# Two-layer gated trunk: x loaded first, shift and scale by contraction chunk, the other modulation groups in the merge

**Trace summary.** The page is one execution under the profiler, slowest core; times in us unless marked ns, Lnnn a source line. Parts: engine busy times, 40 slices in busy tenths (PEclk is TensorE's granted clock), DMA queues, the critical chain, the costliest instruction groups (busy, mean ns, idle before and its releaser), DMA issues.

```text
span 1744.7 us, 28313 instructions; the slowest of 8 cores (1738.5 to 1744.7 us)
## 1 busy us (share of the span) xinstructions
PE 1560.9 (89%) x8769; PEld 777.6 (45%) x8928; DVE 901.4 (52%) x1650; ACT 694.6 (40%) x1591; POOL 287.9 (17%) x343
## 2 busy tenths in 40 slices
PE   2349999999887999999985899999988999999996
PEld 1124444555543444444443444445554444444443
DVE  0186665566642344444488765556664344444455
ACT  0283442666731222222287334156673322222244
POOL 2000000133401110100053000013341101000035
PEclk8559999999998999999997899999998999999999
DMA  9980131200198515503295213030006505053055
GB/s 141 204 175 2 26 52 15 35 1 2 29 132 108 61 19 68 61 1 50 59 243 178 43 26 52 1 49 1 1 3 96 61 1 61 1 61 50 1 201 198
DMA packets 104804, 112.01 MB, mean 64 GB/s; under 512 B 8842, under 2 KB 93322, under 8 KB 104656
## 3 DMA queue, kind: packets, MB, share of 16 engines
q0 software_dynamic: 84528, 61.18, 27.4%
q1 hardware_dynamic: 20132, 49.02, 8.6%
HBM read 151.59 MB, written 19.78 MB: 98 GB/s over the span
## 4 chain that ended last, share of the span: by engine, by line
PE 77%; DVE 7%; issue 5%; ACT 4%; DMA 4%; another core or an unknown queue 1%; POOL 1%; DVEq 0%; ACTq 0%; POOLq 0%
PE bank L348 70%; DMA arena<-ada_w 4%; PE bank L579 2%; DVE arena L1052 1%; DVE arena L967 1%; PE bank L556 1%; PE bank L558 1%; DVE arena L971 1%; PE bank L564 1%; ACT arena L678 1%; PE bank L593 1%; PE bank L639 1%; ACT arena L738 1%; DVE arena L1231 0%
## 5 line engine op out<-in xcount | busy, mean ns | idle before, releaser
L348 PE MATMUL bank<-arena 128*128 128x512 bf16 (+2 forms) x7137 | 1405.7, 354 | 63.4 <-DMA arena<-ada_w 45.5
L348 PEld LDWEIGHTS bank<-arena 128*128 128x128 bf16 (+2 forms) x7296 | 638.8, 99 | 784.8 <-issue 110.5
L1196 DVE TENSOR_TENSOR arena<-bank,arena 128x512 f32<-128x512 f32 (+1 forms) x240 | 142.9, 599 | 317.2 <-PE bank L348 311.5
L856 ACT ACTIVATE arena<-bank 128x512 f32<-128x512 f32 (+1 forms) x240 | 125.2, 523 | 440.0 <-DVE arena L1203 215.8
L1312 POOL TENSOR_SCALAR arena<-arena 128x256 bf16<-128x256 f32 x120 | 110.0, 932 | 43.8 <-DVE arena L1152 43.8
L1364 POOL TENSOR_TENSOR arena<-arena 128x1024 f32<-128x1024 f32 (+1 forms) x34 | 80.0, 2352 | 153.4 <-DVE arena L1236 131.2
L1096 DVE TENSOR_TENSOR arena<-arena,bank 128x512 bf16<-128x512 bf16 (+1 forms) x80 | 46.1, 594 | 81.1 <-ACT bank L762 81.1
L762 ACT ACTIVATE bank<-bank 128x512 f32<-128x512 f32 (+1 forms) x80 | 39.5, 508 | 100.1 <-PE bank L348 100.1
L423 PE MATMUL bank<-arena 128*128 128x128 bf16 (+1 forms) x272 | 28.6, 270 | 56.2 <-ACT arena L694 48.7
L1287 POOL DMA_DIRECT2D arena<-w_in x22 | 19.4, 886 | 345.1 <-PE bank L348 212.7
L1170 DVE SCALAR_TENSOR_TENSOR arena<-bank,arena 128x256 bf16<-128x256 f32 (+1 forms) x136 | 56.4, 478 | 29.9 <-ACT arena L817 27.0
(11 more groups left out here) (124 smaller groups left out, 1287.7 us busy)
## 6 DMA issues: line engine op xcount, KB each, us to landing
arena<-w_in POOLq DMA_DIRECT2D x22, 1024.0 KB, 18.0
arena<-xin SPq DMA_DIRECT2D x32, 512.0 KB, 12.7
arena<-ada_w POOLq DMA_DIRECT2D x12, 1024.0 KB, 26.5
arena<-w_in POOLq DMA_DIRECT2D x24, 512.0 KB, 14.9
x1s<-arena SPq DMA_DIRECT2D x16, 512.0 KB, 13.3
arena<-x1s SPq DMA_DIRECT2D x16, 512.0 KB, 5.8
y<-arena SPq DMA_DIRECT2D x16, 512.0 KB, 4.0
arena<-w_oc POOLq DMA_DIRECT2D x8, 512.0 KB, 8.9
```

What stands on the lines that cost most here:

```text
L348: ins = pe.matmul(out, lhsT=lhs(k), rhs=rhs(k), start=(k == 0), stop=(k == n - 1))
L856: act.activation(out=gsg[i][:, 0:Wd], in_=banks[bank("M.g", l, dm, bi, i)][:, 0:Wd], func=AF.Sigmoid).then_inc(*ev("act_M", "M.sig", l, dm ...
L1196: dve.tensor_tensor(out=t_, in0=p, in1=gsg[i][:, 0:Wd], op=ALU.mult).then_inc(*ev("dve_M", "M.mul", l, dm, bi, i))
```

**Old kernel.**

| what | value |
|---|---|
| time, median of 3 runs | 1747.2 us (1745.81 to 1748.0) |
| the profiled execution's own time | 1746.22 us |
| its span on the slowest core | 1744.7 us |
| PE busy | 1560.9 us (89%) |
| DVE busy | 901.4 us (52%) |
| ACT busy | 694.6 us (40%) |
| mean granted TensorE clock, core 0 | 0.946 |
| TensorE at work (PE), 0 to 160 us | 70.8 us |
| DMA moved over the span | 112.01 MB, mean 64 GB/s |

**Reference program.**

```python
shift, scale, gate = split(silu(c) @ W_ada + b_ada)        # W_ada: 1024 x 3072
h = rmsnorm(x, pre_g) * (1 + scale) + shift
a, g_a, u, v_b, g_b, q, k, v_c, g_c, z_lr, g_m = split_cols(h @ W_in)
y_a = pool_mixer(a) * silu(g_a)
y_b = sgu_mixer(u, v_b) * silu(g_b)
y_c = rmsnorm(gla_scan(q, k, v_c, ...), gla_g) * silu(g_c)
m = sum_i sigmoid(g_m[i]) * (y_i @ W_o[i])
x = x + gate * rmsnorm(m @ W_out, post_g)
```

**Modification.** Layer 0's first four modulation groups (shift and scale) are loaded as eight chunks of 128 rows x 2048 columns, into eight buffers, once x tile 3 has landed. Eight tiles of x are requested ahead of them, normalised without waiting for the modulation, transposed and written raw to hT; the modulation is then applied in place, a block at a time. The other nine tiles are handled inside A, whose block order changes. The last two groups of layer 0 and all six of layer 1 are computed in layer 0's merge, one behind each output block of 128 features (dm), with the weights as the stationary operand. The bias and gains arrive as columns through one transpose, and part of the small setup moves into B.

```diff
-    for c in range(6):
-        w(0, ("ada", c), c * K8, K8)
-    w(0, "a", 0 * K8, K8, ("ada.full", 0, 0))
-    w(0, "ga", 1 * K8, K8, ("ada.full", 0, 1))
+    w(0, "a", 0 * K8, K8, ("adaw", 4))
+    w(0, "ga", 1 * K8, K8)
...
-    w(1, ("ada", 0), 5 * K8, K8, ("C.full.q", 0, 19))
...
-    w(0, ("m", 0), 0, 20480, ("ada.full", 1, 5), ("ada.full", 1, 2), ("ada.full", 1, 3))
+    w(0, ("m", 0), 0, 20480, ("C.full.k", 0, 19), ("C.full.v", 0, 16, 1))
...
+    w(0, ("ada", 4), -1, K8, ("C.full.y", 0, 16), ("C.sq", 0, 16, 3))
+    w(0, ("ada", 5), -1, K8, ("adac.full", 0))
     w(0, ("m", 2), 0, 20480, ("M.full.p", 0, 1, 4, 2))
+    w(1, ("ada", 0), -1, K8, ("adac.full", 1))
+    w(1, ("ada", 1), -1, K8, ("adac.full", 2))
...
+        adach = [r([128, 2048], BF16) for _ in range(8)]
...
+        XSEQ = (0, 1, 2, 3, 4, 5, 6, 7, 8, 9, 10, 11, 16, 12, 13, 14, 15)
+        ADAC = ((0, 4), (0, 5), (1, 0), (1, 1), (1, 2), (1, 3), (1, 4), (1, 5))
-        AORD = (0, 4, 1, 2, 3)
+        AORD = (0, 1, 2, 4, 3)
...
+        def pe_head(pe):
+            pe.wait_ge(*at("identb"))
+            pe.wait_ge(*at("scT"))
+            for t in range(4):
+                pe_x0(pe, t)
+            ab = [fill(pe, "main", ("ada", 0, cg), ("ada.row", cg)) for cg in range(4)]
+            for c in range(8):
+                pe.wait_ge(*at("adaw", c))
+                for cg in range(4):
+                    ins = pe.matmul(banks[ab[cg]][0:2, :], lhsT=scT[:, c, :], rhs=adach[c][:, cg * 512:(cg + 1) * 512],
+                                    start=(c == 0), stop=(c == 7))
...
+                if c < 4:
+                    pe_x0(pe, 4 + c)
...
+        def pe_late(pe, it):
+            for t in {5: (8, 9, 10, 11), 8: (16, 12, 13, 14), 9: (15,)}.get(it, ()):
+                pe_x0(pe, t)
+
+        def pe_adac(pe, i):
+            l, cg = ADAC[i]
+            pe.wait_ge(*at("w", l, ("ada", cg)))
+            wv = W[l, ("ada", cg)]
+            b = fill(pe, "main", ("adac", i), ("adac.add", i))
+            for j in range(4):
+                ins = mm8(pe, banks[b][:, 2 * j:2 * j + 2], lambda k: wv[:, k, j * 128:(j + 1) * 128],
+                          lambda k: scT[:, k, :])
+            ins.then_inc(*ev("pe_ada", "adac.full", i))
...
+        def dve_x0_mod(dve, bi):
...
+            for k in range(8):
+                dve.tensor_scalar(out=hT[:, k, c0:c0 + Wd], in0=hT[:, k, c0:c0 + Wd], scalar1=modcs[0][:, 8 + k, sq:sq + 1],
+                                  scalar2=modcs[0][:, k, sq:sq + 1], op0=ALU.mult, op1=ALU.add).then_inc(
+                    *ev("dve_P0", "P0.hT", 0, tl[-1]))
...
+        def dve_late(dve, it):
+            for t in {5: (8, 9, 10, 11), 8: (16, 12, 13, 14), 9: (15,)}.get(it, ()):
+                dve_x0_xn(dve, t)
+            for bi in {7: (2,), 10: (4,), 11: (3,)}.get(it, ()):
+                dve_x0_mod(dve, bi)
...
+                if l == 0 and it == 1:
+                    load_to(0, "vb")
+                if l == 0 and it == 8:
+                    load_to(0, "q")
...
+            for c in range(8):
+                if c == 0:
+                    pool.wait_ge(*at("x", 0, 3))
+                pool.dma_start(out=adach[c], in_=ada_w[0][c * 128:(c + 1) * 128, 0:2048]).then_inc(
+                    *evd("adaw%d" % c, "adaw", c))
...
+            load_to(0, "ga")
             pool_small(pool, 0)
-            load_to(0, "q")
...
+            for t in range(8):
+                sp_x0(sp, t)
+            for t in XLATE[0:4]:
+                sp_x0(sp, t)
             sp_small(sp, 0)
...
```

More of the change, by code:

```diff
@@ L210, in emit_program @@
         scT = rc([128, 8, 2], BF16)
+        adcs = [rc([128, 40], F32) for _ in range(2)]
+        smask = rc([128, 512], BF16)
         pool_wb = rc([128, 4, 128], BF16)
@@ L224, in emit_program @@
         crow = Region(arena, SC_O, EX_O)([2, 1024], F32)
[L225 to L235, removed]
+        stgs = [Region(arena, SC_O + 4096, EX_O)([128, 4, 128], F32), Region(arena, MT_O + 24576, CO_O)([128, 4, 128], F32)]
+        r = Region(arena, YC_O, MT_O)
+        modr = r([2, 2048], F32)
+        adr = [r([40, 128], F32) for _ in range(2)]
+        r = Region(arena, YC_O + 4 * NT * 2, MT_O)
         xt = [r([128, 1024], F32) for _ in range(8)]
-        xnb0 = [r([128, 1024], BF16) for _ in range(2)]
-        tmod0 = r([128, 8, 128], F32)
+        xnb0 = [r([128, 1024], BF16) for _ in range(4)]
         junk0 = r([128, 1024], BF16)
-        st00 = [r([128, 4], F32) for _ in range(4)]
+        ssx = r([128, 17], F32)
+        rsx = r([128, 17], F32)
+        r = Region(arena, MT_O, CO_O)
+        adach = [r([128, 2048], BF16) for _ in range(8)]
         r = Region(arena, MT_O, CO_O)
@@ L387, in pe_setup @@
             ins.then_inc(*ev("pe_setup", "crow.full"))
+            pe.wait_ge(*at("adr"))
+            b = fill(pe, "main", ("adr",), ("adc",))
+            for l in range(DEPTH):
+                ins = pe.transpose(out=banks[b][:, l * 64:l * 64 + 40], in_=adr[l], identity=ident_f[0:40, 0:40])
+            ins.then_inc(*ev("pe_setup", "adr.full"))
         def pe_small(pe, l):
@@ L394, in pe_small @@
             ins.then_inc(*ev("pe_setup", "WT.full", l))
-        def pe_ada(pe, l):
-            pe.wait_ge(*at("scT"))
[L398 to L412, removed]
-                                   identity=ident_f[0:2, 0:2])
-            ins.then_inc(*ev("pe_ada", "cols.full", l, j0))
+        def pe_x0(pe, t):
+            c0, R = TILES[t]
+            pe.wait_ge(*at("P0.xn", 0, t))
+            b = fill(pe, "main", ("tp", 0, t), ("P0.raw", 0, t))
+            pv = pbf(b).rearrange("p (k t) -> p k t", t=128)
+            for k in range(8):
+                ins = pe.transpose(out=pv[:, k, 0:R], in_=xnb0[xslot(t)][0:R, k * 128:(k + 1) * 128],
+                                   identity=ident_b[0:R, 0:R])
+            ins.then_inc(*ev("pe_P0", "P0.full", 0, t))
@@ new lines, in pe_head @@
+        def pe_head(pe):
+            pe.wait_ge(*at("identb"))
+            pe.wait_ge(*at("scT"))
+            for t in range(4):
[6 more added lines that the diff above has]
+                                    start=(c == 0), stop=(c == 7))
+                    if c == 7:
+                        ins.then_inc(*ev("pe_ada", "ada.full", 0, cg))
+                if c < 4:
+                    pe_x0(pe, 4 + c)
+            pe.wait_ge(*at("ada.row", 1))
+            pe.wait_ge(*at("ada.row", 3))
+            b = fill(pe, "main", ("cols",), ("modc", 0, 0))
+            for j in range(16):
+                ins = pe.transpose(out=banks[b][:, 2 * j:2 * j + 2], in_=modr[0:2, j * 128:(j + 1) * 128],
+                                   identity=ident_f[0:2, 0:2])
+            ins.then_inc(*ev("pe_ada", "cols.full"))
@@ L453, in pe_A @@
                         *ev("pe_A", "A.full.g", l, it))
+                    if l == 0:
+                        pe_late(pe, it)
                 elif it < 18:
@@ L483, in pe_B @@
                     pe_A_y(pe, l, 18 + t)
+                if t == 2 and l == 0:
+                    pe_small(pe, 0)
             pe.wait_ge(*at("WT", l))
@@ L623, in pe_M @@
                             *ev("pe_M", "M.full.p", l, dm, bi, i))
+                if l == 0:
+                    pe_adac(pe, dm)
         def pe_O(pe, l):
@@ L650, in pe_program @@
             pe_setup(pe)
[L651 to L655, removed]
+            pe_head(pe)
             for l in range(DEPTH):
@@ L666, in act_setup, with act_x0_sq @@
             act.activation(out=crow, in_=crow, func=AF.Silu).then_inc(*ev("act_setup", "crow.silu"))
+            act.wait_ge(*at("ones"))
+        def act_x0_sq(act, t):
+            R = TILES[t][1]
+            act.wait_ge(*at("x", 0, t))
+            if XSEQ.index(t) >= 1:
+                act.wait_ge(*at("P0.sq", 0, XSEQ[XSEQ.index(t) - 1]))
+            act.activation(out=junk0[0:R, :], in_=xt[XSEQ.index(t) % 8][0:R, :], func=AF.Square,
+                           accum_out=ssx[0:R, t:t + 1]).then_inc(*ev("act_P0", "P0.sq", 0, t))
@@ new lines, in act_x0_rstd @@
+        def act_x0_rstd(act, t0, t1, R):
+            act.wait_ge(*at("P0.sq", 0, max(range(t0, t1), key=XSEQ.index)))
+            act.activation(out=rsx[0:R, t0:t1], in_=ssx[0:R, t0:t1], func=AF.Ln, bias=epsc[0:R, :], scale=1.0 / D).then_inc(
+                *ev("act_P0", "P0.ln", 0, t0))
+            act.wait_ge(*at("P0.ln", 0, t0))
+            act.activation(out=rsx[0:R, t0:t1], in_=rsx[0:R, t0:t1], func=AF.Exp, scale=-0.5).then_inc(
+                *ev("act_P0", "P0.rstd", 0, t0))
+            for t in range(t0, t1):
+                table[("P0.rstd", 0, t)] = table[("P0.rstd", 0, t0)]
@@ new lines, in act_x0_raw, with act_head @@
+        def act_x0_raw(act, t):
+            c0, R = TILES[t]
+            act.wait_ge(*at("P0.full", 0, t))
+            act.activation(out=hT[:, :, c0:c0 + R], in_=pbf(bank("tp", 0, t)).rearrange("p (k t) -> p k t", t=128)[:, :, 0:R],
```

(132 more changed lines are left out.)

47 lines of the change are left out of this document (17 added, 30 removed).

**Outcome.** Change in run time: -3.0%.

The changed kernel takes 1693.64 us (median of 4 runs, 1691.83 to 1695.31) against 1746.51 us before, a ratio of 0.9696 (95% interval 0.9679 to 0.9713): 53 us faster. The profiled execution took 1695.31 us, its slowest core spans 1693.8 us. So the two traces are 50.9 us apart (spans of 1744.7 and 1693.8 us), the medians 53. Time and range fell as forecast, but two terms of the sum did not. Some executions of these kernels are slower, with a lower granted clock on the cores of one die; the ratios leave them out, and they move no median given here by more than 0.7 us.

The account below looks back on a forecast made before the run. The prediction took the tensor engine to be idle for want of data, not speed, where the change acts. From 1747.2 us it subtracted 48 for the head and 8 for the merge, giving 1691 us, range 1673 to 1711.

Parts of the forecast that it names:

- 48 us in the head: Head: branch A starts 64 us earlier, less 5 us of transposes and about 11 us of stalls given back within A.
- 8 us in the merge: Merge: 28.7 us of layer 1's modulation goes, about 20 us of column groups with hand-overs comes in; net 8.
- The step from 127.6 to about 63 us: Head: with x loaded first, branch A's matmuls start near 63 us instead of 127.6, 64 us earlier.
- Start of A: Head: last modulation load near 54 us, about 9 us of work behind it, so branch A starts near 63.
- Given back inside A: Branch A: nine late tiles' transposes cost 5 us, stalls of the tensor engine on vector and scalar engines about 11 us.
- its way to a loss: GpSimd's in-order queue delivers weights late in A and four merge places; 15 us in each gives 1751; slower: 0.03.
- Removed from G: Layer 1's modulation, from 517.5 to 543.5 us, goes, with slower matmuls at the lowered clock: 28.7 us in all.
- plain waiting for weights: Layer 1's modulation before the change, 517.5 to 543.5 us: 15.5 us of it was said to be waiting for weights.
- Eight modulation groups in the merge: Merge: eight column groups of 32 weight loads with two-column matmuls, 2.3 us each, about 20 us with hand-overs, no wait expected.
- x goes first: Head: x is requested ahead of the modulation weights, four tiles landing near 16 us, so branch A starts 64 us earlier.

**Why the prediction hit the time with two terms wrong.**

**What was forecast and what came.** The forecast was 1691 us, from a gain of 48 us in the head and 8 us in the merge. The changed kernel took 1693.6. The traces show 25.5 us in the head (end of A at 176.8 instead of 202.3 us) and about 24 us in G and the merge. The one was 22.5 us too high, the other 16 too low, and the sum hides both. The step from 127.6 to about 63 us was well founded; that the whole came within 3 us is luck.

**Start of A: right.** A's first matmul was forecast near 63 us instead of 127.6, and measured at 66.3, 61.3 us earlier.

**Given back inside A: the first step that failed.** The prediction gave 16 us, transposes of the late tiles and stalls on the vector and scalar engines. It was 35.8, since A ends only 25.5 us earlier. The late work was sized about right, at 19: 6.6 us of transposes, 8.7 us of waits, most of them on the scaling, the copy and the modulation, and 3.8 us that A's own matmuls were busy longer, at a mean granted clock of 0.83 instead of 0.92 (windows of the traces, 66.2 to 177.1 and 127.6 to 202.6 us). What the sum lacked is a wait of 16.8 us, from 70 to 87 us, for ga, the weights of A's gate (13 to 18 us on the eight cores). The prediction followed the modulation's loads to their landing and stopped there; A needs two more loads of 1 MB each, queued behind them. It named late branch weights only as its way to a loss, 15 us in each of four places, and put nothing for them into the sum. The trace has this for the wait of one core:

```profile
70.00:80.00 10.00, 0.00 (x0) 0.00 (x0) 2.18 (x4) 0.53 (x1) 1.21 (x3) 0.50 0.99 189
```

(A stretch's row: length, busy us of PE, PEld, DVE, ACT and POOL, granted clock, share of the DMA engines, GB/s. TensorE does nothing while the channels are full.) With the last five tiles of x held back until those weights had landed, the wait was 8.6 us and the time 1687.4 instead of 1693.6: x and weights share the channels. The Trainium skill, "DMA: Bandwidth & Descriptors", section "Issuing engines are not separate DMA queues", says that transfers run on the same 16 engines and interleave, whoever starts them. The trace agrees: with SyncE's loads of x held back, GpSimd's load of ga landed at 77.1 instead of 86.4 us, though it had been requested only 1.6 us earlier. What the other half of the wait comes from is open.

**Removed from G: right in its sum.** Taking layer 1's modulation out of G was to bring 28.7 us, and from the end of C to the end of G the changed kernel needs 29.9 us less. The 15.5 us of "plain waiting for weights" within the forecast were misread: they are the landing of the last load in the chain of waits. TensorE worked on other groups meanwhile and waited for weights 5.9 us in two waits; of the 26.0 us it was busy for 15.1. The timeline of the kernel before has both waits:

```profile
531.45 3.57 PE L348 MATMUL bank<-arena 128*2 128x512 bf16 x8 [3.46 <-DMA arena<-ada_w]
537.50 2.34 PE L348 MATMUL bank<-arena 128*2 128x512 bf16 x8 [2.48 <-DMA arena<-ada_w]
```

With layer 1's modulation alone put back between the halves of G, but in its new form, the kernel took 1711.8 us, 18 us more (14.7 us in the traces). So the larger part is the place: in the kernel before, the last of these loads was requested only at 521.7 us, when a group in front of it had freed its buffer.

**Eight modulation groups in the merge: the second step that failed.** About 20 us were forecast, from the 0.07 us of one transpose for each pair of weight load and matmul. It was 8 x 0.80 = 6.4 us, 25 ns a pair: 0.80 us is by how much the period of an output block grew, from 35.70 to 36.50 us. The row priced was that of the last tile's transposes, which move 64 columns each at a granted clock of 0.50 (a full tile's move 128), while these matmuls move two columns each at 1.00. It was the price of the wrong shape and the wrong clock, and for the full late tiles it was too low. The timeline of the kernel before has both kinds of tile:

```profile
124.78 1.01 PE L423 MATMUL bank<-arena 128*128 128x128 bf16 x8 [1.80 <-ACT arena L686]
126.71 0.58 PE L423 MATMUL bank<-arena 64*128 64x64 bf16 x8 [0.92 <-ACT arena L694]
```

The merge's matmuls by shape, 525 to 820 us of the changed kernel (busy us, mean ns of one; the means overlap):

```profile
L348 PE MATMUL bank<-arena 128*128 128x64 bf16 x320 | 10.6, 193 | 0.0
L348 PE MATMUL bank<-arena 128*128 128x2 bf16 x256 | 7.5, 163 | 0.0
```

The Trainium skill, "TensorE: Matmul & The Clock Gate", section "Wait — 56ns, not 53.3ns?", states that the time from one matmul's start to the next never falls below about 25 ns, however few columns it has. The trace agrees: 0.80 us / 32 = 25 ns, with a weight load to each matmul.

**What made the head shorter: not what the prediction named.** It began with "x goes first": asking for x ahead of the modulation. Three parts of the head were undone or isolated:

- x asked for only after the modulation, all else as changed: 1686.0 us, faster than with x first (1693.6). The channels are full in either order (a share of the DMA engines of 0.99 to 1.16 in each 10 us from 10 to 60 us), and with x first the weights of A come last.
- The nine late tiles done ahead of A instead of inside it: 1684.2 us, faster as well. A's early start at 66.3 us bought a wait, and deferring made A itself longer.
- The kernel before, with the squares of x waiting for shift and scale alone and the two gate groups computed behind P0: 1731.6 us instead of 1746.1.

The last one names the main cause in the head. In the kernel before, shift and scale were ready at 50.8 us, but ScalarE's first square ran at 76.7, because it waited for the gate groups, which P0 doesn't use. The wait and its end in the trace of before, as waits and as timeline:

```profile
ACT arena L678 <- DVE arena L946: 71.7, 1, 71.7
```

```profile
50.60 0.19 DVE L946 COPY arena<-bank 128x32 f32<-128x32 f32 x1 [2.09 <-PE bank L412]
...
76.74 1.06 ACT L678 ACTIVATE arena<-arena 128x1024 bf16<-128x1024 f32 x1 [71.72 <-DVE arena L946]
```

By the end of A the head's 25.5 us come out as follows. With the norms still behind the modulation and all 17 tiles ahead of A, but the gate groups gone from the head, A ended at 172.5 us, 29.8 us earlier than before; 16.2 of these are had by moving the gate groups behind P0 alone. Letting the first eight norms run under the modulation's loads brought A's end to 165.3, 7.2 more. Deferring nine tiles into A put it back to 176.8, a loss of 11.5. Of the 13.6 us between 29.8 and 16.2, up to 9.0 are the gate groups' own work, which still stands ahead of A when they are only moved behind P0, from 101.9 to 110.9 us. How the rest divides among their bytes, the chunked loads and the lighter work per tile was not tried apart. These ends of A are those of the slowest core of each trace. By the medians of the eight cores (200.1 us before, 184.8, 172.1, 163.4 and 172.3 for the changed kernel) the steps are 28.0, of which 15.3, then 8.7 and a loss of 8.9, and the whole is 27.8: each step is good to some 3 us.

So the main causes of the measured 53 us are two waits for modulation that nothing nearby needed: in the head the gate groups in front of P0 (14.5 us by the medians when only that wait is changed), in G layer 1's groups with their late loads (18 us when they are put back in their new form). Together that is some 32 us. The rest is mostly the cheaper form of these groups and their going out of the head, of which only the form in G was measured apart (10.9 us of G's time).

**What to carry to other kernels.**

When a start is moved forward, follow the next operand too: the work does not run from its first matmul but from the last of its early loads, and on full channels an order only decides who waits. Look for what a wait covers beyond what its reader uses, here gate columns in front of a norm. And price a small matmul from a row of its own shape.

**What the runs showed of the hardware.**

The granted clock of a stretch is not yet the rate at which TensorE works. With the late tiles ahead of A it was half (1.2 GHz) at 60 to 70 us; with the norms put behind the modulation on top of it, it was given as full (2.4 GHz), and stayed so until A, with TensorE busy for 3 to 4 us of every 10. Windows, 60 to 70 us, first the former, then the latter:

```profile
60.00:70.00 10.00, 2.28 (x21) 2.25 (x22) 7.25 (x22) 4.17 (x10) 0.00 (x0) 0.50 1.09 160
```

```profile
60.00:70.00 10.00, 4.00 (x32) 3.02 (x32) 3.01 (x4) 9.63 (x21) 0.00 (x0) 1.00 1.03 262
```

But a tile's eight transposes took 1.01 us in the latter, no less than in the kernel before with one wait changed, where the granted clock was 0.50 at that time. In the changed kernel a tile at 39 us took 0.62 us. The timelines, in this order:

```profile
62.42 1.01 PE L412 MATMUL bank<-arena 128*128 128x128 bf16 x8 [1.46 <-DVE arena L1016]
```

```profile
62.94 1.01 PE L424 MATMUL bank<-arena 128*128 128x128 bf16 x8 [1.80 <-ACT arena L696]
```

```profile
39.11 0.62 PE L412 MATMUL bank<-arena 128*128 128x128 bf16 x8
```

When A began the rate did differ: its first 32 matmuls took 7.07 us with the clock given as full and 8.06 us in the other kernel.

The start of the changed kernel shows the same. Its granted clock is given as 1.00 for 20 to 30 us, but the weight loads of 512-column matmuls, after an idle of 2.6 us, follow each other by 0.41 to 0.43 us, twice the 0.22 us of A's matmuls later (3.45 us for 16), as this timeline shows:

```profile
28.16 0.11 PEld L426 LDWEIGHTS bank<-arena 128*2 128x2 bf16 x2 [2.62 <-issue]
28.57 0.13 PEld L426 LDWEIGHTS bank<-arena 128*2 128x2 bf16 x1 [0.30 <-issue]
29.00 0.13 PEld L426 LDWEIGHTS bank<-arena 128*2 128x2 bf16 x1 [0.30 <-issue]
```
